# First stage of a decoder block kernel: all scalings first, quarters copied into tile slots, tile sums in five wide operations

**Profiler page.** The page is one execution under the profiler, slowest core; times in us unless marked ns, Lnnn a source line. Parts: engine busy times, 40 slices in busy tenths (PEclk is TensorE's granted clock), DMA queues, the critical chain, the costliest instruction groups (busy, mean ns, idle before and its releaser), DMA issues.

```text
span 2979.2 us, 39403 instructions; the slowest of 8 cores (2968.2 to 2979.2 us)
## 1 busy us (share of the span) xinstructions
PE 2801.1 (94%) x14250; PEld 1281.8 (43%) x14250; DVE 1778.8 (60%) x2431; ACT 468.4 (16%) x706; POOL 332.9 (11%) x632
## 2 busy tenths in 40 slices
PE   0899999999999999999999999999999998999980
PEld 0344444444444444444444444444444443444430
DVE  7954545545574555655543344434789999865556
ACT  4301111011101111111111111111211111211110
POOL 0000111111110111011111100002111111000000
PEclk9999999999999999999999999999999999999995
DMA  9568888888888889899999977767988889777749
GB/s 263 79 104 138 121 130 131 128 137 122 132 130 140 120 124 136 121 137 130 120 158 161 167 141 131 131 124 202 292 221 219 209 233 290 180 174 174 173 135 345
DMA packets 153499, 484.51 MB, mean 163 GB/s; under 512 B 13536, under 2 KB 62048, under 8 KB 136416
## 3 DMA queue, kind: packets, MB, share of 16 engines
q0 software_dynamic: 79168, 283.16, 61.6%
q1 hardware_dynamic: 74144, 198.83, 21.5%
HBM read 628.08 MB, written 136.97 MB: 257 GB/s over the span
## 4 chain that ended last, share of the span: by engine, by line
PE 88%; DVE 5%; DMA 3%; issue 1%; SPq 1%; ACT 0%; DVEq 0%; ACTq 0%
PE ps L374 87%; DMA BIG<-x 1%; DVE PL L957 1%; DVE BIG L611 1%; DMA ys_hold<-STG 1%; PE ps L453 1%; DVE BIG L1010 1%; DMA BIG<-gate_hold 1%; SPq L1028 1%; PE ps L369 0%; DVE BIG L614 0%; PE ps L400 0%; DVE SV L611 0%; DVE STG L1003 0%; SPq L1062 0%
## 5 line engine op out<-in xcount | busy, mean ns | idle before, releaser
L374 PE MATMUL ps<-BIG,WR 128*128 128x512 bf16 x12320 | 2706.2, 379 | 12.2 <-DVE WR L614 8.8
L374 PEld LDWEIGHTS ps<-BIG,WR 128*128 128x128 bf16 x12320 | 1201.1, 98 | 1471.3 <-issue 23.4
L611 DVE TENSOR_TENSOR WR<-WR 128x2048 bf16<-128x2048 bf16 (+1 forms) x396 | 403.5, 1042 | 51.1 <-PE ps L369 46.4
L611 DVE TENSOR_TENSOR BIG<-ps,SV 128x512 f32<-128x512 f32 x292 | 194.6, 687 | 341.9 <-PE ps L374 330.2
L1181 POOL DMA_DIRECT2D WR<-win x300 | 159.1, 532 | 1715.8 <-PE ps L374 1615.9
L614 DVE TENSOR_TENSOR WR<-WR 128x2048 bf16<-128x2048 bf16 (+1 forms) x264 | 274.3, 1039 | 0.0
L369 PE MATMUL ps<-hh,WR 128*128 128x16 bf16 x1536 | 262.0, 171 | 5.1 <-ACT PL L514 3.6
L579 ACT ACTIVATE SV<-ps 128x512 f32<-128x512 f32 x132 | 78.8, 597 | 1107.7 <-PE ps L374 990.3
L701 DVE TENSOR_TENSOR SV<-SV,ps 128x512 f32<-128x512 f32 x132 | 90.6, 686 | 259.7 <-ACT SV L603 259.5
L611 DVE TENSOR_TENSOR SV<-ps,SV 128x512 f32<-128x512 f32 x216 | 143.9, 688 | 85.6 <-PE ps L374 79.2
L603 ACT ACTIVATE SV<-ps 128x512 f32<-128x512 f32 x132 | 78.8, 597 | 695.6 <-PE ps L374 695.6
(11 more groups left out here) (85 smaller groups left out, 811.6 us busy)
## 6 DMA issues: line engine op xcount, KB each, us to landing
WR<-win POOLq DMA_DIRECT2D x300, 512.0 KB, 8.6
wbr_half<-wbr POOLq DMA_DIRECT2D x64, 512.0 KB, 14.0
WR<-wbr_half POOLq DMA_DIRECT2D x128, 256.0 KB, 7.9
BIG<-x SPq DMA_DIRECT2D x27, 1024.0 KB, 16.2
gate_hold<-BIG SPq DMA_DIRECT2D x27, 1024.0 KB, 6.6
WR<-wo POOLq DMA_DIRECT2D x52, 512.0 KB, 10.4
BIG<-gate_hold SPq DMA_DIRECT2D x17, 1024.0 KB, 12.4
ys_hold<-STG SPq DMA_DIRECT2D x16, 896.0 KB, 22.7
```

The source lines that it names most:

```text
L374: ins = t.matmul(bank(g, name)[:, 0:TH], w[:, k * 128:(k + 1) * 128], operand(g, m, k), start=fresh and k == 0, stop=k == K - 1, skip_grou ...
L611: return v.tensor_tensor(out=out, in0=in0, in1=in1, op=ALU.add)
```

**Starting point.**

| what | before |
|---|---|
| time, median of 3 runs | 2974.9 us (2974.48 to 2989.62) |
| the profiled execution's own time | 2980.74 us |
| its span on the slowest core (core 1) | 2979.2 us |
| spans of the 8 cores | 2968.2 to 2979.2 us |
| mean granted TensorE clock, by core | 0.982 to 0.986 |
| PE busy | 2801.1 us, 94% |
| DVE busy | 1778.8 us, 60% |
| ACT busy | 468.4 us, 16% |
| share of the chain that ended last, by engine | PE 88%, DVE 5%, DMA 3% |

**Reference program.**

```python
D_MODEL = 4096                        # x is (2, 4096, 4096) float32
h = rmsnorm(x, norm_w[l])             # x * rsqrt(mean(x*x) + 1e-6) * norm_w
proj = jnp.einsum('bsd,de->bse', h, w_in[l])
u_p, z_p, u_c, b_c, c_c, z_c, g_logit = jnp.split(proj, SPLIT_POINTS, axis=-1)
y_pool = causal_multiscale_pool(u_p, pool_w[l], pool_scale[l]) * jax.nn.silu(z_p)
y_conv = causal_gated_shortconv(u_c, b_c, c_c, conv_w[l], conv_b[l]) * jax.nn.silu(z_c)
br = jnp.einsum('bsnc,ncd->bsnd', jnp.stack([y_pool, y_conv], axis=2), w_branch[l])
gates = jax.nn.sigmoid(g_logit.reshape(b, s, N_BRANCHES, d) + gate_b[l])
merged = jnp.sum(gates * br, axis=2)
x = x + jnp.einsum('bsd,de->bse', merged, w_out[l])
return rmsnorm(x, final_norm_w)
```

**Modification.**

- VectorE now only scales in the slice loop; it waits for ScalarE's copies of two slices ago and for nothing else.
- ScalarE copies all four quarters of a slice, in two operations of 128x1024, into the slots of M3, M6, M7 and M4.
- TensorE multiplies slice p out of these four slots, once both copies are made.
- After the loop VectorE makes M1, M5 and M2, then (when TensorE is through slice 15) M7 and M6 in place, each in one operation over all 16 slices (128x8192). The first weight sums stand among them.
- In slice 15 the matmuls go column by column, and each finished column releases its sigmoids; a small sigmoid ahead of them loads the table.
- In group 0 each product waits for its own tile alone.

```diff
--- before.py
+++ after.py
@@ -189,8 +189,8 @@
             return [semaphore(n) for n in names.split()]
 
 
-        pe_prod, pe_h21, pe_h12, pe_halo, pe_mix, pe_hsum, pe_sums, pe_first, pe_fsum = semaphores(
-            "pe_prod pe_h21 pe_h12 pe_halo pe_mix pe_hsum pe_sums pe_first pe_fsum")
+        pe_prod, pe_h21, pe_h12, pe_halo, pe_mix, pe_hsum, pe_sums, pe_first, pe_fsum, pe_gate = semaphores(
+            "pe_prod pe_h21 pe_h12 pe_halo pe_mix pe_hsum pe_sums pe_first pe_fsum pe_gate")
 
         s3_copied, s1_copied, s4_copied, ha_copied, hb_copied = semaphores(
             "s3_copied s1_copied s4_copied ha_copied hb_copied")
@@ -203,7 +203,8 @@
             "c12_made d2_made c11_made c21_made d1_made c22_made")
         ones_set, inv_min, inv_set, acc_made, hacc_made, mean_made, rs_made = semaphores(
             "ones_set inv_min inv_set acc_made hacc_made mean_made rs_made")
-        hmean_made, hrs_made, h_raw, h_sums, hh_made = semaphores("hmean_made hrs_made h_raw h_sums hh_made")
+        hmean_made, hrs_made, h_raw, h_sums, hh_made, table_set = semaphores(
+            "hmean_made hrs_made h_raw h_sums hh_made table_set")
         lvl_made, pl_made, t16_made, pl_fixed, pool_y, pool_tiles = semaphores(
             "lvl_made pl_made t16_made pl_fixed pool_y pool_tiles")
         cv_made, y_tap1, y_tap0, y_gated, conv_y, conv_tiles = semaphores(
@@ -337,8 +338,9 @@
             def activations(g, m):
                 kind, n = GROUPS[g]
                 if g == 0:
-                    t.wait_ge(h_sums, 16 * 5)
                     t.wait_ge(h_copied, 16 * 2)
+                    if m not in (M3, M4):
+                        t.wait_ge(h_sums, SUM_ORDER.index(m) + 1)
                 elif kind == "br":
                     t.wait_ge((lo_in if BRANCHES[n][0] == 0 else hi_in)[m], 16)
                 elif kind == "wl":
@@ -392,14 +394,26 @@
                 if p == 0:
                     t.wait_ge(mean_made, 2)
                     t.wait_ge(hmean_made, 1)
-                t.wait_ge(h_raw, 2 * (p + 1))
-                for ch in range(2):
-                    for col in range(4):
-                        at = p // 2 * WSLOT + p % 2 * 1024 + ch * 512 + col * 128
-                        for th in range(2):
-                            ins = t.matmul(ps[2 * col + th][:, 0:TH], WR[:, at:at + 128],
-                                           HRAW[p % 2][:, (2 * ch + th) * TH:(2 * ch + th + 1) * TH],
-                                           start=p == 0 and ch == 0, stop=p == 15 and ch == 1)
+                t.wait_ge(h_copied, 2 * (p + 1))
+
+                def first(ch, col):
+                    at = p // 2 * WSLOT + p % 2 * 1024 + ch * 512 + col * 128
+                    for th in range(2):
+                        ins = t.matmul(ps[2 * col + th][:, 0:TH], WR[:, at:at + 128], tile(p, RAW_TILE[th, ch]),
+                                       start=p == 0 and ch == 0, stop=p == 15 and ch == 1)
+                    return ins
+
+                if p < 15:
+                    for ch in range(2):
+                        for col in range(4):
+                            ins = first(ch, col)
+                    ins.then_inc(pe_first, 1)
+                    continue
+                for col in FIRST_COLS:
+                    first(0, col)
+                    ins = first(1, col)
+                    if col != FIRST_COLS[-1]:
+                        ins.then_inc(pe_gate, 1)
                 ins.then_inc(pe_first, 1)
 
             for g in range(NG):
@@ -474,6 +488,9 @@
         HRS = D2[:, 0:64]
         HRAW = [PL[:, 0:4 * TH], PL[:, 4 * TH:8 * TH]]
 
+        RAW_TILE = {(0, 0): M3, (0, 1): M7, (1, 0): M6, (1, 1): M4}
+        SUM_ORDER = [M1, M5, M2, M7, M6]
+        FIRST_COLS = [0, 2, 1, 3]
         FIRST_OUT = [0, 5, 2, 1, 3, 4, 6, 7]
         FIRST_SEM = [0, 1, 2, 3, 8, 9, 10, 11]
         FACC = [STGf[:, 0:TH], STGf[:, TH:2 * TH]]
@@ -501,16 +518,25 @@
                 a.activation(out=RSB[:, th * TH:(th + 1) * TH], in_=RSA[:, th * TH:(th + 1) * TH],
                              func=AF.Sqrt).then_inc(rs_root, 1)
             for p in range(16):
-                a.wait_ge(h_raw, 2 * (p + 1))
-                a.activation(out=tile(p, M3), in_=HRAW[p % 2][:, 0:TH], func=AF.Copy).then_inc(h_copied, 1)
-                a.activation(out=tile(p, M4), in_=HRAW[p % 2][:, 3 * TH:4 * TH], func=AF.Copy).then_inc(h_copied, 1)
-
-            a.wait_ge(h_copied, 16 * 2)
-            a.wait_ge(h_sums, 16 * 5)
-            a.wait_ge(pe_first, 16)
+                H = HRAW[p % 2]
+                a.wait_ge(h_raw, 2 * p + 1)
+                if p < 7:
+                    a.wait_ge(h_raw, 2 * p + 2)
+                a.activation(out=TILES[:, p, M3:M6 + 1:M6 - M3], in_=H[:, 0:T].rearrange("q (i c) -> q i c", i=2),
+                             func=AF.Copy).then_inc(h_copied, 1)
+                a.wait_ge(h_raw, 2 * p + 2)
+                a.activation(out=TILES[:, p, M7:M4 + 1], in_=H[:, T:2 * T].rearrange("q (i c) -> q i c", i=2),
+                             func=AF.Copy).then_inc(h_copied, 1)
+            a.wait_ge(rs_root, 2)
+            a.activation(out=RSB[:, 0:1], in_=RSB[:, 0:1], func=AF.Sigmoid).then_inc(table_set, 1)
             for b in FIRST_OUT:
                 n, ch, th = b // 4, b // 2 % 2, b % 2
                 br, m = GATES[n]
+                done = FIRST_COLS.index(b // 2) + 1
+                if done < 4:
+                    a.wait_ge(pe_gate, done)
+                else:
+                    a.wait_ge(pe_first, 16)
                 a.activation(out=quadrant((PLf, WB)[n], th, ch), in_=ps[b][:, 0:TH], func=AF.Sigmoid,
                              bias=pcol((PC_GB0, PC_GB1)[br] + m + 16 * ch)).then_inc(first_sig, 1)
 
@@ -719,8 +745,6 @@
                 add(dst(M2), dst(M6), dst(M4))
                 sub(dst(M7), dst(M7), dst(M4))
                 sub(dst(M6), dst(M6), dst(M3)).then_inc(made, 1)
-
-            RAW_TILE = {(0, 0): M3, (0, 1): M7, (1, 0): M6, (1, 1): M4}
 
             def up_pool(g, n):
                 G = n // 2
@@ -950,23 +974,26 @@
                 H = HRAW[p % 2]
                 if p >= 2:
                     v.wait_ge(h_copied, 2 * (p - 1))
-                    v.wait_ge(h_sums, 5 * (p - 1))
-                    v.wait_ge(pe_first, p - 1)
                 for ch in range(2):
 
                     v.scalar_tensor_tensor(out=H[:, ch * T:(ch + 1) * T], in0=chunk(XP[p], ch),
                                            scalar=pcol(PC_NORMW + p + 16 * ch), in1=RSA, op0=ALU.mult,
                                            op1=ALU.mult).then_inc(h_raw, 1)
-                v.wait_ge(h_raw, 2 * (p + 1))
-                a11, a21, a12, a22 = (H[:, i * TH:(i + 1) * TH] for i in range(4))
-                add(tile(p, M1), a11, a22).then_inc(h_sums, 1)
-                sub(tile(p, M7), a12, a22).then_inc(h_sums, 1)
-                sub(tile(p, M6), a21, a11).then_inc(h_sums, 1)
-                add(tile(p, M5), a11, a12).then_inc(h_sums, 1)
-                add(tile(p, M2), a21, a22).then_inc(h_sums, 1)
-
+            v.wait_ge(h_copied, 16 * 2)
+
+            def all_of(t):
+                return TILES[:, :, t]
+
+            add(all_of(M1), all_of(M3), all_of(M4)).then_inc(h_sums, 1)
+            add(all_of(M5), all_of(M3), all_of(M7)).then_inc(h_sums, 1)
             sums_first(0)
+            add(all_of(M2), all_of(M6), all_of(M4)).then_inc(h_sums, 1)
             sum_t4(0)
+            v.wait_ge(pe_first, 16)
+            v.wait_ge(h_sums, 3)
+            sub(all_of(M7), all_of(M7), all_of(M4)).then_inc(h_sums, 1)
+            sub(all_of(M6), all_of(M6), all_of(M3)).then_inc(h_sums, 1)
+
             for g in range(NG):
                 if g:
                     c21_c22(g - 1)
```

**After the run.** Change in run time: -0.51%.

| what | before | after |
|---|---|---|
| time, median of 5 runs | 2975.71 us | 2961.16 us |
| ratio of the times, 95% interval | | 0.9949 (0.9933 to 0.9965) |
| the profiled execution's own time | 2980.74 us | 2961.16 us |
| its span on the slowest core | 2979.2 us | 2959.6 us (core 0) |
| PE busy | 2801.1 us | 2796.4 us |

The kernel is 14.6 us faster by the medians, half a per cent. The profiled execution of before was itself some 5 us above the median of before, so the two traces differ by more (19.6 us in span) than the kernels do, and stretches are compared rather than ends.

The account below looks back on a forecast made before the run. The prediction took VectorE to pace the slice loop before and TensorE after. Its terms, 5.7 + 3.5 + about 1.3 = 10.5 us, gave 2964.5 us; it expected 2965 us, with 2957 to 2973 holding 8 times in 10.

Parts of the forecast that it names:

- VectorE set the pace of the slice loop: Slice loop: TensorE loses about 8 us to VectorE; after the change TensorE, at 3.6 us a slice, becomes the pace.
- The later start: First direct matmul: TensorE starts about 2.2 us later, at 78.3 us, since it waits for the copies.
- The length of the direct stretch: Direct matmuls in the slice loop: 60.1 us instead of 68; with the start at 78.3, they end 5.7 us earlier.
- The gap ahead of group 0: Between direct matmuls and group 0: column order and early table load leave perhaps 0.3 of 3.8 us, gaining 3.5.
- The clock behind the gap: The 42 us behind the gap: the granted clock holds instead of 0.94, up to 2.5 us, about 1.3 in the sum.
- The feared opposite: First stage: denser matmuls pull the clock to 0.78 for 60 us, costing 17 us, about 2982 us; no separate chance given.
- The wide sums: After the loop: at most 6.8 us each, M7 and M6 near 152 us, before TensorE needs M7 near 159; no cost.
- the shift reaches the end: From group 0 on: TensorE has no idle, so the earlier start should carry through to the kernel's end.

**Why the prediction was right in direction and short in size.**

The forecast was 2965 us in a range from 2957 to 2973, most likely within 0.5%. Measured were 2961.16 us, 14.6 us less than before in place of the 10.5 summed up. The ratio, 0.9949 with an interval of 0.9933 to 0.9965, lies on the 0.5% line and decides neither side of it.

**Main cause: VectorE set the pace of the slice loop, and the change took the tile sums off it.** Before, each slice cost VectorE 4.26 us (two scalings, 2.40 us together, and five small sums), and would have cost TensorE 3.46 us (16 matmuls at 0.216 us, the spacing of an unbroken stretch). The direct matmuls took 67.55 us from the first start to the last before and 57.10 us after. With five small VectorE operations a slice put back into the changed loop, and the copies, the tile slots and the end of the stage kept, they took 67.16 us and the kernel 2971.1 us: 10 of the 14 us come and go with VectorE's load (the small sums and the waits for them). Undoing only the new end of the stage (column order in slice 15, early table load, sigmoids released by column) left them at 57.05 us.

**The later start** (the matmuls now wait for the copies) was forecast at 2.2 us and measured at 2.10.

**The length of the direct stretch** was the term that was mis-sized most. I took 60.1 us, the busy time of the 256 matmuls before, as what they need without waits, and so 7.9 us less than the 68 us of before; measured were 10.45 us less. Busy time counts each matmul until its end: the trace gives it 0.379 us, while the next one starts 0.216 us later. (The trace models these ends, so 0.379 is no measurement of its own.) In an unbroken stream the tails lie under each other, but at each of the 12 waits inside the old loop (0.65 us each, 7.8 in all) one tail of some 0.16 us stood alone and was booked as busy. That is 12 x 0.16 = 2.0 us of the 2.55 by which the term was short. The other half microsecond isn't resolved: the changed kernel's cores differ more than that (56.4 to 57.9 us). The spacing can be read from a stretch without waits (49 matmuls of the products; start us, length us, what; from the changed kernel with the old end of the stage):

```profile
155.58 10.59 PE ps L376 x49
```

At that spacing 256 matmuls take 55.1 us from the first start to the last, and the first ten, which lay 0.43 us apart, add some 2.1: an estimate of 57.2 us, against 57.10 measured. The Trainium skill, page "TensorE: Matmul & The Clock Gate", section "Single matmul latency", has (398 + N)/2.4 ns for one matmul at full clock, 379 ns at N = 512, the duration that the trace gives. Its section "Back-to-back issue gap" has N/2.4 + 2.5 = 216 ns for the isolated gap and about 131 ns a matmul for a sustained stream of weight loads and matmuls. Here a sustained stream of such pairs was spaced by 216 ns, and the measurement decides.

**The gap ahead of group 0** was forecast to shrink by 3.5 us and shrank by 3.64, from 4.03 to 0.39. Column order and early table load alone, on the old loop, brought it only to 1.67 us: ScalarE's last copies still came with slice 15, and the table load of 1.28 us after them. In the changed kernel the table is loaded at 110.8 us and the first sigmoid comes at 131.8. The Trainium skill, page "ScalarE: Activation LUTs", section "What ACT_TABLE_LOAD costs", gives 1283 ns for the load and about 1380 ns of drain, 2.66 us together. The load agrees to the nanosecond; but in the old loop with the new end of the stage only 2.15 us lie between the start of the last copy and the start of the first sigmoid, the copy itself and the load included, so no full 1.38 us of drain shows here and the measurement decides.

**The clock behind the gap** was put at about 1.3 us, 2.5 at most; it was 1.99. With the gap restored in the changed kernel, groups 0 to 2 took 77.24 us instead of 75.70; with the short gap of 1.67 us in the old kernel they took 75.70. So the dip hung on the gap, as forecast, and not on the slow loop, though not every core with the gap had it (7 of 8 in each kernel). The feared opposite, that denser matmuls would pull the clock down, didn't happen: the granted clock stands at 1.00 from 78 to 190 us in the slowest core's trace.

**The wide sums** indeed never hold TensorE up, but the margin was far thinner than I said. I put the last sum near 152 us and TensorE's need for M7 near 159, taking 7 us for each of the three products ahead. At full clock a product with its halo is 16 pairs of 0.24 us, 3.9 us, so M7's weights are wanted some 11.6 us after group 0 starts, near 145.8 us. Only the first product behind the gap was slow in the kernel before, 6.4 us on its slowest core with pairs 0.45 us apart; the two behind it took 3.9 us there too. It held because the sums were faster as well: 4.42 us each, not 6.8. They end at 143.2, the weight sum behind them at 144.3, and about 1.5 us are left. Made in 16 small operations each they took 10.8 us for two instead of 8.8, and TensorE waited 0.9 us. And when group 0 was made to wait for all five sums, the gap was 9.45 us and the kernel took 2972.7 us, 11.7 more: four fifths of the gain would have been lost without the release of each product by its own tile.

That the shift reaches the end held: behind the start of group 0 TensorE's waits sum to 10.6 to 12.2 us after and 10.5 to 13.7 before, on the six cores of each trace whose records are complete. The four parts sum to 14.0 us beside 14.6 by the medians; the difference isn't resolved by one profile each.

**What to carry to other kernels.**

When one engine paces a loop that feeds another, work that the loop doesn't need at once can be gathered behind it, if the consumer's own next steps cover it; compute that cover at the speed it will have after the change, and release the consumer piece by piece. Don't take the busy time of a pipelined engine as its time without waits: use the spacing of instructions in an unbroken stretch. A table load is off the path only if its engine has finished its earlier work, so getting that engine ahead is part of the gain.

**What the runs showed of the hardware that I had not expected.**

- The same gap doesn't always cost clock. A gap of 3.9 to 4.1 us was followed by a longer stretch of groups 0 to 2 (77.2 to 78.4 us) on 7 of 8 cores in the kernel before and on 7 of 8 with the new loop and the old end of the stage; on core 3 of the one and core 4 of the other it was 75.7 us with a granted clock of 1.00. The gap of 1.67 us left 75.7 on all eight cores, the gap of 9.45 us gave 77.1 to 78.4 on all eight. TensorE's waits of 0.65 us in nearly every slice of the old loop left the granted clock at 1.00 (91 to 140 us).
- The first ten direct matmuls after 10 to 12 us of idleness were spread over some 4 us in both kernels, although these stretches show a granted clock of 1.00 on the slowest cores. Their starts lay 0.427 us apart, twice the 0.216 us of the later ones, and 512 columns in 0.427 us are 1.2 GHz. Core 0 of the variant with small sums shows the lower level, 0.50, for the same 4 us. I read this as a slow stretch that the record of the granted clock misses at times. The line of the kernel after (columns as in the stretches above):

```profile
76.00:80.00 4.00, 4.00 (x10) 1.43 (x11) 4.00 (x5) 3.36 (x4) 0.00 (x0) 1.00 1.07 176
```

- A sum over 16 slots of 512 elements that lie 3,584 apart costs 4.42 us in one operation, 0.276 us for each 512, against 0.338 us (10.82 us for 32, measured on another chip) in operations of 512.
